# New interleaving lists for the five engines of a hybrid S5 and convolution encoder block

## The diff under test

Only the lists TURNS change, for all five engines. Every generator, tile, wait and transfer stays as it was; what differs is the order in which each engine's steps are emitted up to the end of the mixing stage. Ahead of the first S step of TensorE the list before has 81 steps of U and the new one 90. The tail of TensorE's list (M64 and all behind it) is the same.

```diff
 TURNS = {
     "pe":
-        "N14 U1 N2 U5 N1 U2 N1 U1 N1 U2 N1 U1 N1 U4 Q1 U13 Q1 U10 Q1 U17 Q1 U18 P1 U1 P1 U3 P1 U2 P1 U1 S2 U1 S2 U2 S2 U3 P1 U2 P1 U3 S2 U1 S1 U1 S2 U1 S1 U2 "
-        "S1 U16 S1 U2 S2 U2 S2 P1 U1 S2 U3 P1 U8 S1 U1 S2 U1 S1 U1 S2 U2 S1 U15 S1 U1 P1 U6 S2 P1 S1 U1 S1 U1 S2 U1 P1 U2 P1 U4 S2 U1 S2 U1 S2 U1 S1 U17 S1 U6 "
-        "P1 U2 S2 P1 S1 U1 S1 U2 S2 U5 P1 U2 S2 P1 S1 U1 S2 U1 S1 U2 S1 U12 S1 U4 P1 U2 S2 P1 U1 S2 U1 S2 P1 U1 P1 U6 S2 U1 S2 U1 S2 U1 S1 P1 U5 P1 U6 S1 U1 S2 "
-        "U2 S2 U1 S2 P1 U3 P1 U1 S2 U1 S2 U1 S2 U1 S1 U10 S1 U5 P1 U1 S2 P1 S1 U1 S1 U1 S2 U3 P1 U1 P1 U2 S2 U1 S2 U1 S2 U2 S1 U11 S1 U1 P1 U4 S2 P1 S1 U1 S1 "
-        "U1 S2 P1 U1 P1 U3 S1 U1 S2 U1 S2 U1 S1 U1 S1 U8 S1 U27 M64 W19 F2 W3 F2 W1 F2 W3 F2 W1 F2 W3 F2 W2 F2 O3 F2 O301 ",
+        "N14 U2 N2 U4 N1 U1 N2 U1 N2 U3 Q1 U8 Q1 U12 Q1 U23 Q1 U13 P1 U3 P1 U3 P1 U1 P1 U5 P1 U11 S2 U1 S2 U1 S2 U8 S2 U1 S2 U1 S2 P1 U1 S1 U5 P1 U2 P1 U9 S1 "
+        "U2 S2 U2 S2 P1 U1 S2 U2 P1 U6 S1 U1 S2 U1 S2 U1 S1 U1 S1 U16 S1 U2 S2 U1 P1 U1 S2 U1 S1 U1 S1 U3 P1 U5 S2 U1 S2 U1 S2 U2 S1 U16 S1 U5 P1 U3 S2 P1 U1 "
+        "S2 U2 S2 P1 U2 P1 U5 S5 U1 S1 U2 S1 U11 S1 U3 P1 U3 S2 P1 S1 U1 S1 U1 S2 P1 U1 P1 U4 S2 U1 S2 U1 S2 U1 S1 U12 S1 P1 U5 S2 P1 S1 U1 S1 U1 S2 P1 U1 P1 "
+        "U4 S2 U1 S2 U1 S2 U1 S1 P1 U5 P1 U5 S1 U2 S2 U1 S2 U1 S2 U2 P1 U1 P1 U3 S2 U1 S2 U1 S2 U1 S1 U11 S1 U3 P1 U2 S2 P1 U1 S2 U1 S2 P1 U1 P1 U3 S1 U1 S2 U1 "
+        "S2 U1 S1 U1 S1 U8 S1 U30 M64 W19 F2 W3 F2 W1 F2 W3 F2 W1 F2 W3 F2 W2 F2 O3 F2 O301 ",
     "act":
-        "N21 U3 N1 U1 N2 U2 N1 P1 N1 U1 N1 U1 N2 U2 Q2 N1 U2 Q2 U1 X1 U1 X1 U2 X1 R1 Q3 X1 U1 Q1 U2 X1 U2 X1 U2 R1 U2 Q1 U2 Q1 U2 Q1 U2 Q1 U1 X2 P1 Q2 P2 X1 R1 "
-        "X3 Q2 P1 X1 R1 X3 T5 U5 P2 U1 P1 U1 P1 U2 P2 T1 U1 T1 S2 T1 U1 S2 T1 P1 T4 P1 T2 P2 T1 U2 T1 S2 T1 S3 T2 U1 S2 T1 S3 U1 S6 T1 P1 T1 U1 T1 P1 U4 T3 U1 "
...
-        "P2 U1 S1 P2 U1 P2 U1 S3 U1 S4 U1 S9 U4 S1 U1 S1 U3 M1 U10 M24 W16 F1 W1 F1 G1 F1 W2 F1 G1 F1 G1 W1 F1 W1 F1 W1 G2 W1 F2 G1 W1 G1 F1 W1 F1 W1 G2 W1 F1 "
-        "G1 W1 G1 F1 W2 G1 F2 W2 F1 G4 O129 ",
+        "N21 U3 N1 U1 N3 U1 N1 P1 N1 U1 N1 Q2 U1 N1 Q1 X1 N1 U1 Q1 U1 X1 U1 X1 R1 U1 Q1 U1 Q1 U1 Q1 U1 Q1 U1 X1 U1 X1 R1 Q1 X1 Q1 U1 Q1 U2 X1 U2 Q1 U2 X1 U2 P1 "
+        "U2 Q1 U2 Q1 U2 P1 U1 P2 X1 R1 X3 Q2 X1 R1 X3 T5 P2 U1 P2 U3 P2 U1 P1 U1 P1 U5 T6 U2 T2 S2 T1 S2 T3 U1 T1 U1 T4 P1 U1 S2 T1 S2 P1 S2 T1 S10 T3 P1 U2 T4 "
...
+        "U1 S3 U1 S7 U1 S4 U2 S2 U4 M1 U13 M24 W16 F1 W1 F1 G1 F1 W2 F1 G1 F1 G1 W1 F1 W1 F1 W1 G2 W1 F2 G1 W1 G1 F1 W1 F1 W1 G2 W1 F1 G1 W1 G1 F1 W2 G1 F2 W2 "
+        "F1 G4 O129 ",
     "dve":
-        "Q1 N25 P2 N3 P1 N1 Q1 N1 Q1 N2 Q2 N1 Q5 U1 Q1 U1 Q7 U1 Q1 U1 Q1 U1 P1 U1 P1 U1 P1 U1 P2 U1 P1 U1 P2 U1 Q1 U2 Q1 U1 P1 U1 Q1 U1 Q1 P1 U1 Q1 U1 P2 U1 Q1 "
-        "U1 P1 U1 P1 U1 P1 U1 P1 U1 P1 U1 P2 U1 T1 U1 P1 U1 P1 U1 P1 U1 P1 U1 P2 U1 P1 U1 P1 U1 P3 K2 P1 T1 P4 U1 K1 S1 U1 K1 S1 T1 U1 S1 T1 S2 U1 S1 U1 S1 U2 "
...
-        "S2 U1 S2 P1 S1 U1 P1 S2 T1 P3 U1 P2 S2 K2 S1 K1 S1 K1 S14 M80 W15 F1 W1 F3 G1 W1 G1 F2 G2 F2 W2 F1 G1 F2 G1 W2 F2 G2 W1 G2 F2 G1 F1 W1 F2 W1 G2 W1 F2 "
-        "G2 W1 G2 F1 G1 W1 F1 G1 W1 F1 G1 F2 G1 W2 F2 W1 F1 G1 W1 G6 O154 ",
+        "Q1 N22 P1 N6 Q1 N1 P1 N1 Q1 N2 Q4 P1 N1 Q9 U2 Q4 P3 U1 P2 U1 P2 U1 P1 U1 P1 U1 P1 U1 P1 U1 P2 U1 P1 U1 Q1 U1 Q1 U1 P1 U1 Q1 U1 Q1 U1 Q1 U1 P1 U1 P1 Q1 "
+        "U2 P2 U2 P1 U1 T1 P1 U1 P1 U1 P1 U1 P2 U1 P1 U1 P1 U1 P1 U1 P2 U1 K2 U1 P1 K1 U1 K1 P1 U1 P7 U1 P2 U1 T1 P1 U4 T1 U1 S2 T1 S5 U1 S1 T1 U1 T1 S2 U1 S1 "
...
+        "S2 T1 P2 U1 P1 S2 P1 U1 S1 K2 S1 K2 S1 U1 S2 T1 S1 U1 P1 T1 P1 S2 U1 S1 P1 S1 U1 S1 U1 S2 T1 S1 U1 P1 S2 T1 P2 U1 P4 U1 P1 S2 K2 S1 K2 S15 M80 W15 F1 "
+        "W1 F3 G1 W1 G1 F2 G2 F2 W2 F1 G1 F2 G1 W2 F2 G2 W1 G2 F2 G1 F1 W1 F2 W1 G2 W1 F2 G2 W1 G2 F1 G1 W1 F1 G1 W1 F1 G1 F2 G1 W2 F2 W1 F1 G1 W1 G6 O154 ",
     "pool":
-        "E6 W8 D63 M1 D1 M1 D1 M1 D1 M1 D2 M30 O104 ",
+        "E6 W8 D63 M1 D1 M1 D3 M1 D1 M31 O104 ",
     "sp":
-        "N25 S17 D7 S4 D8 S4 D3 S2 D3 S1 D10 S1 D3 M1 D1 M5 D1 M1 D1 M5 D9 M1 D4 M36 F18 O11 ",
+        "N25 S17 D6 S4 D8 S4 D4 S2 D4 S1 D8 S1 D3 M1 D1 M1 D1 M2 D1 M1 D1 M1 D1 M1 D1 M5 D4 M1 D7 M36 F18 O11 ",
```

## The program it belongs to

```python
h      = rms_norm(stream, g_mix_pre)                 # stream: 16 meta tokens + 2048, D = 2048
u_s, x_c, b_c, c_c, gl_s, gl_c = split(h @ w_in)     # 1024, 3 x 1024, 2 x 2048 columns
# branch S: complex diagonal scan in both directions, 64 groups of 64 states
for direction in range(2):
    s = scan(A_bar[direction], B_bar[direction] u_s, reverse=direction == 1)
    y += re(C[direction] s)                          # y starts as u_s * d_skip
y_s = gelu(y); y_s = y_s * sigmoid(y_s @ w_glu + b_glu); y_s = y_s @ w_s_up
# branch C: gated centred short convolution
y_c = (b_c * dwconv3(c_c * x_c)) @ w_c_up
merged = sigmoid(gl_s + gb_s) * y_s + sigmoid(gl_c + gb_c) * y_c
stream = stream + rms_norm(merged @ w_o, g_mix_post)
gate, up = split(rms_norm(stream, g_ffn_pre) @ w_ffn_in)
return stream + rms_norm((silu(gate) * up) @ w_ffn_out, g_ffn_post)   # meta tokens removed
```

## Where the time went without the edit

| what | before |
|---|---|
| measured time, median of 3 | 1866.63 us (1806.34 to 1916.17) |
| profiled execution: its own time | 1804.64 us |
| its span, slowest core | 1803.5 us (cores 1795.7 to 1803.5) |
| TensorE busy | 1744.5 us, 97% |
| VectorE busy | 697.5 us, 39% |
| ScalarE busy | 515.4 us, 29% |
| chain that ended last, share of TensorE | 88% |

### Its profile

The page is one execution under the profiler, slowest core; times in us unless marked ns, Lnnn a source line. Parts: engine busy times, 40 slices in busy tenths (PEclk is TensorE's granted clock), DMA queues, the critical chain, the costliest instruction groups (busy, mean ns, idle before and its releaser), DMA issues.

```text
span 1803.5 us, 26665 instructions; the slowest of 8 cores (1795.7 to 1803.5 us)
## 1 busy us (share of the span) xinstructions
PE 1744.5 (97%) x9871; PEld 869.8 (48%) x10024; DVE 697.5 (39%) x870; ACT 515.4 (29%) x971; POOL 120.1 (7%) x262
## 2 busy tenths in 40 slices
PE   5999999999999899999999999999999999999998
PEld 3686555544444344444544444444444444444443
DVE  4577898898887114417510101010101010101023
ACT  5774666565655120015400000000000000101010
POOL 1000000000000011000000000000000000000000
PEclk9999999999999999999999999999999999999999
DMA  9637444456757869856944445464554422434457
GB/s 235 195 115 148 79 86 84 72 120 125 149 111 148 200 114 228 218 127 192 255 80 71 81 83 103 71 115 84 100 102 84 80 36 68 90 65 80 81 150 226
DMA packets 90541, 218.65 MB, mean 121 GB/s; under 512 B 34672, under 2 KB 35312, under 8 KB 86160
## 3 DMA queue, kind: packets, MB, share of 16 engines
q0 software_dynamic: 31744, 121.71, 39.5%
q1 hardware_dynamic: 55504, 90.07, 16.7%
q10 hardware_dynamic: 3168, 5.15, 0.8%
HBM read 302.29 MB, written 36.24 MB: 188 GB/s over the span
## 4 chain that ended last, share of the span: by engine, by line
PE 88%; DMA 3%; issue 3%; SPq 2%; ACT 2%; DVE 1%; POOL 0%; ACTq 0%; DVEq 0%; POOLq 0%
PE ps L1592 34%; PE ps L1129 19%; PE ps L1599 17%; PE ps L1424 5%; PE ps L541 3%; PE ps L1325 3%; PE ps L535 2%; SPq L1823 2%; PE ps L1319 2%; DMA wus<-w_in 1%; PE ps L1291 1%; PE ps L941 1%; DMA xin<-xseq 1%; DMA gs_d<-keep 0%; PE ps L850 0%
## 5 line engine op out<-in xcount | busy, mean ns | idle before, releaser
L1592 PE MATMUL ps<-hN,wf 128*128 128x512 bf16 x2759 | 605.1, 379 | 3.0
L1592 PEld LDWEIGHTS ps<-hN,wf 128*128 128x128 bf16 x2816 | 275.4, 98 | 331.8
L1129 PE MATMUL ps<-hT,wr 128*128 128x512 bf16 (+1 forms) x1887 | 379.9, 354 | 10.5 <-ACT keep L1191 7.2
L1599 PE MATMUL ps<-wfo,agr 128*128 128x512 bf16 x1380 | 302.6, 379 | 1.5
L1129 PEld LDWEIGHTS ps<-hT,wr 128*128 128x128 bf16 x1920 | 181.6, 98 | 180.9 <-issue 14.8
L1675 DVE TENSOR_TENSOR agr<-ps,sgt 128x512 bf16<-128x512 f32 x88 | 60.8, 691 | 536.7 <-PE ps L1592 536.7
L1599 PEld LDWEIGHTS ps<-wfo,agr 128*128 128x128 bf16 x1408 | 137.8, 98 | 166.1
L1642 ACT ACTIVATE sgt<-ps 128x512 f32<-128x512 f32 x88 | 52.3, 597 | 536.2 <-PE ps L1592 536.1
L1424 PE MATMUL ps<-wo,mgd 128*128 128x512 bf16 x500 | 111.0, 379 | 1.3 <-DVE mgd L1393 0.6
L1684 DVE TENSOR_TENSOR facc<-ps,gp2a 128x512 f32<-128x512 f32 x24 | 16.6, 692 | 212.2 <-ACT sqj L1651 212.2
L1651 ACT ACTIVATE sqj<-ps 128x512 bf16<-128x512 f32 x32 | 19.1, 597 | 267.9 <-PE ps L1599 267.9
(11 more groups left out here) (213 smaller groups left out, 1364.2 us busy)
## 6 DMA issues: line engine op xcount, KB each, us to landing
wf<-w_ffn_in POOLq DMA_DIRECT2D x88, 512.0 KB, 5.1
wr<-w_in POOLq DMA_DIRECT2D x52, 512.0 KB, 6.3
wfo<-w_ffn_out POOLq DMA_DIRECT2D x16, 1408.0 KB, 9.8
xb<-xT SPq DMA_DIRECT2D x16, 512.0 KB, 4.7
yc_d<-keep SPq DMA_DIRECT2D x32, 256.0 KB, 3.3
yr<-yc_d SPq DMA_DIRECT2D x32, 256.0 KB, 9.6
wo<-w_o POOLq DMA_DIRECT2D x16, 512.0 KB, 14.1
xr<-xseq SPq DMA_DIRECT2D x16, 512.0 KB, 8.7
```

The lines of the kernel that those rows point to most:

```text
L1129: ins = e.matmul(d_bank(k, name)[:, 0:hi - lo], lhsT=w[:, q, :], rhs=src[:, q, lo:hi], start=q == 0, stop=q == nk - 1)
L1592: ins = e.matmul(k.ps[n % 6][:], lhsT=w[:, q, :], rhs=k.hN[:, q, 512 * blk:512 * blk + 512], start=q == 0, stop=q == 15)
L1599: ins = e.matmul(k.ps[t][:], lhsT=k.agr[:, 11 * kc + q, 128 * t:128 * t + 128], rhs=k.wfo[kc][:, q, :], start=kc == 0 and q == 0, stop=kc ...
```

## On the chip

Slower: a run takes 0.6% more time than it did.

| what | before | after |
|---|---|---|
| measured time, median of 20 runs each | 1807.81 us | 1838.01 us (1810.46 to 2145.82) |
| ratio to before, 95% interval | | 1.006 [1.003, 1.0089] |
| mean of the runs in which every core kept its clock | 1807.4 us (23 runs, timed with the first experiments) | 1813.0 us (6 runs, 1810.46 to 1816.37) |
| span of cores 0 to 5, median, in the profiled execution | 1797.5 us | 1806.1 us |
| idle TensorE, 50 to 100 us, median of cores 0 to 5 | 1.1 us | 5.9 us |

The account below looks back on a forecast made before the run. The prediction took TensorE to bound the kernel wherever the change acts, so that only idle time could change. Its terms were 1804.6 - 2.9 - 4.8 + 4 = 1801 us, with a range of 1788 to 1865 us.

Parts of the forecast that it names:

- TensorE bounds the kernel, and only its idle time can be won or lost: Wherever the change acts: TensorE's 1744.5 us of work stay, and only its 59.5 us of idle time can change.
- Nine more half-pieces of the convolution branch cover the wait for Ub, 2.9 us gained: Ahead of the first scan matmul: 11.2 us of useful work covers TensorE's 2.89 us wait for Ub, gaining 2.9 us.
- Half of the 9.6 us of waits behind keep and Vst gained, 4.8 us: TensorE's waits behind the gates' evictions into keep (7.2 us) and behind Vst (2.4 us): half, 4.8 us, counted as gained.
- Eight scan blocks give 4 us back: In the scans, starting about 8 us later: new small waits of some 0.5 us per block, 4 us lost.
- The rival, a stall of 4 us in each of eight blocks: Scans: VectorE's chain short, TensorE stalls 4.0 us per block, 32 to 36 us, ending about 1838 us; no separate chance.
- the term of the gates: Gates' evictions into keep: 7.2 us of TensorE waits, half of which was counted within the 4.8 us gain.

## Afterwards

### Why the prediction was wrong

The forecast was a small gain, 1801 us where the profiled execution of before took 1804.6 us. Measured was a small loss, a ratio of 1.006 [1.003, 1.0089], of which 5.6 us (1813.0 against 1807.4 us) are explained here. **The main cause is one stall behind the scans: four gate stores are issued behind five loads of yr, 1.25 MB, and take 18 to 22 us to land, so that TensorE stands 12.3 us behind the gates' evictions (median of cores 0 to 5) where it stood 6.0 us. With the five loads and the four stores exchanged on SyncE, and nothing else, the stores that then go first landed in 6 to 13 us, the wait was 6.4 us, and the kernel took 0.9996 [0.9982, 1.001] of before.** The old lists have the loads ahead of the stores as well; why the new ones pay more for it is open, as said below.

- **TensorE bounds the kernel, and only its idle time can be won or lost: right but for the clock.** On core 4 idle TensorE rose by 9.5 us up to the first GLU matmul, and that matmul came 11.05 us later; the span grew by 11.0 us. The other 1.6 us go with a lower clock behind the stalls, which the sum had at nothing.
- **Nine more half-pieces of the convolution branch cover the wait for Ub, 2.9 us gained: right in itself.** The wait is 4.1 us before and none after on core 4, and from 100 to 200 us idle TensorE fell from 3.8 to 0.0 us (median of six cores). But that gain was spent beforehand: from 50 to 100 us idle TensorE rose from 1.1 to 5.9 us. **The prediction has no term for that stretch and gives no reason; this is the second step that failed.** The new lists put the last four norm transposes ahead of one to four more pieces of u_s, and ScalarE's square of the last tile ahead of two evictions; ScalarE then stood 7.6 us for that tile of x on core 4, against 0.9 us, and TensorE 5.5 us. With both orders put back (and the yr loads behind the stores) the idle time from 50 to 70 us was 1.0 to 1.2 us, as before, but 3.7 us came from 70 to 100 us, most of it behind VectorE's sums of squares.
- **Half of the 9.6 us of waits behind keep and Vst gained, 4.8 us: this is the step that failed.** The wait behind Vst did fall, 2.3 to 0.7 us on core 4, but that behind keep, the larger term, doubled: idle TensorE from 550 to 660 us rose from 6.7 to 12.3 us. The prediction saw that SyncE's list is redrawn there and took it for a gain without following a store: which transfers are in flight when it is issued, how long it then takes, and how many pieces TensorE has left in PSUM. The stores issued from 598 to 612 us took 18 to 22 us to land, by the median of each core, where they had taken 9 to 14 us.
- **Eight scan blocks give 4 us back: wrong, too dear.** From 200 to 550 us idle TensorE rose by 0.5 us only (4.1 to 4.6). The first scan matmuls came 13 us later on core 4 (167.90 to 180.94 us), not 8, and yet the last ones came earlier, at 586.79 us where they had come at 593.29 us. The scans were not hurt by starting later. That these 4 us are about as many as the 4.8 us lost from 50 to 100 us is luck; what is left of the miss is the term of the gates.
- **The rival, a stall of 4 us in each of eight blocks: did not happen.** The loss was made by one stall ahead of the scans and one behind them.

What else was tried on the stall: with the last gT loads, of 256-byte packets, moved behind more stores, the wait stayed (14.1 us) and the kernel took 1.0027 [1.0016, 1.0037]. With the yr loads issued at the same time on ScalarE's queue it stayed too, 12.3 to 14.8 us on four cores, and the one time that can be compared was 1810.92 us. The Trainium skill ("DMA: Bandwidth & Descriptors", Issuing engines are not separate DMA queues) says that transfers started by different engines run on the same 16 DMA engines and interleave; the trace agrees, for with the loads on the other queue the stores still took 16.9 us. With the ends of SyncE's, ScalarE's and GpSimd's lists as before, the stores landed in 9 to 14 us, the wait was 9.5 us, and the kernel took 1.001 [0.9999, 1.002].

The stall costs its clock too. The granted clock of core 4 from 550 to 660 us is 0.92 after and 1.00 before. In the changed kernel it is 1.00 (the 2.4 GHz level) up to 610 us, 0.50 (the 1.2 GHz level) from 620 to 628 us, when TensorE had stood still since 608 us, and 1.00 again from 630 us; the 144 matmuls behind the stall took 33.90 us, 235 ns each, where 112 took 24.34 us before, 217 ns each. The Trainium skill ("TensorE: Matmul & The Clock Gate", Part 1) says that the array falls from 2.4 to 1.2 GHz when it has been idle; the trace agrees, with 0.50 while and just after it stood.

What stays open: the order before has the yr loads ahead of its stores as well, and waits half as long. There nine stores left one by one from 599.79 to 620.14 us on core 4 and not four within 2.6 us, and GpSimd's next weight loads began 3.5 us later (601.95 against 598.42 us), so that its queue had 0.3% of the DMA engines from 600 to 606 us, against 41.9% after. On cores 0, 3 and 5 the shares of that queue from 598 to 612 us are close (48 to 55% and 51 to 58%), and yet their stores took 19 to 21 us against 11 to 14 us, so this was not shown to be the difference, and the weight loads were not moved alone. That the stores leave together, and that the scans end earlier (1.7 to 6.5 us on cores 0, 3, 4 and 5), so that the gates meet these loads at another point, are other candidates, not tested. Nor was it tested whether VectorE's order at the front is what keeps the rest of the loss at 50 to 100 us.

### What to carry to other kernels

When all bytes and matmuls stay and only the order moves, count the idle time of the bounding engine stage by stage, on the same core in both traces, up to the first instruction behind which the orders agree; that finds the place of the loss in one table. A store that frees a tile for the next eviction is urgent, a load for a later stage is not: issue the first ahead of the second, and do not count on a second queue to keep them apart; here it did not. And a wait that is removed gains nothing if a new one stands ahead of it: here 3.8 us went at Ub, and 4.8 us had come 100 us earlier.

### What the runs showed of the hardware

On core 4 the same 256 KB store took 7.9 us to land where SyncE's transfers had the DMA engines nearly to themselves (92.8%, 289 GB/s from 600 to 606 us) and 21.5 us where SyncE's and GpSimd's queues shared them (46.3% and 41.9%, 192 GB/s): the shared engines also moved less in all. GpSimd's share alone does not set it: on cores 0, 3 and 5 it is nearly the same in both kernels from 598 to 612 us (48 to 55% and 51 to 58%), and the stores took 11 to 14 us in one and 19 to 21 us in the other. Moving competing loads from one hardware queue to another brought the store from 21.5 to 16.9 us only.
